# Three down projections by column thirds, with sums and norm per third, and a sixth and seventh weight buffer, in a decoder inference step

**Profiler page.** How to read it: one execution, slowest core, us unless ns; L and a number is a source line. 1 busy time by engine, 2 the same in 40 slices (tenths; PEclk the granted TensorE clock), 3 DMA queues, 4 the chain that set the end, 5 groups by cost and what they waited for, 6 DMA issues and landing times.

```text
span 2998.3 us, 42818 instructions
## 1 busy us (share of the span) xinstructions
PE 2837.8 (95%) x17040; PEld 2549.8 (85%) x17040; DVE 1463.8 (49%) x2015; ACT 550.5 (18%) x717; POOL 1524.7 (51%) x1593
## 2 busy tenths in 40 slices
PE   5999999999999999999878999998889999999997
PEld 4889999879999999999766666766669999999996
DVE  3433343364444444444765565655345544454445
ACT  3212121230000000001332323222221010000002
POOL 3443433275555555554644646454136656556554
PEclk9999999999999999999989999999889999999999
DMA  5341415132222222221100000002411111111111
GB/s 214 114 143 69 136 56 149 33 107 86 75 77 70 70 77 70 70 70 49 54 33 15 18 15 25 10 24 66 125 60 50 49 49 45 46 46 45 49 42 66
DMA packets 93754, 199.91 MB, mean 67 GB/s; under 512 B 25211, under 2 KB 52219, under 8 KB 92831
## 3 DMA queue, kind: packets, MB, share of 16 engines
q1 hardware_dynamic: 91026, 196.27, 20.3%
q10 hardware_dynamic: 2640, 2.44, 0.3%
HBM read 188.07 MB, written 10.61 MB: 66 GB/s over the span
## 4 chain that ended last, share of the span: by engine, by line
PE 86%; DVE 6%; SPq 2%; ACT 2%; POOL 1%; issue 1%; DMA 1%; POOLq 0%; DVEq 0%; ACTq 0%
PE ps L653 69%; PE ps L1873 4%; PE ps L1894 3%; PE ps L612 2%; PE ps L1846 1%; PE ps L1825 1%; PE ps L634 1%; SPq L2126 1%; SPq L2129 1%; DVE k_rest L2054 1%; PE ps L1265 1%; PE ps L1791 1%; SPq L2127 1%; PE ps L1255 1%; DMA ada_raw_start<-in_ada_units 1%
## 5 line engine op out<-in xcount | busy, mean ns | idle before, releaser
L563 POOL TENSOR_TENSOR w_hi<-w_raw,ones 128x256 fp32r<-128x256 f32 x684 | 519.7, 792 | 1035.4 <-PE ps L653 862.6
L568 POOL TENSOR_TENSOR w_lo<-w_raw,w_hi 128x256 fp32r<-128x256 f32 x684 | 630.0, 951 | 13.4
L653 PE MATMUL ps<-hn_head_f,w_hi 128*128 128x344 f32 x2112 | 452.6, 323 | 3.8 <-DVE hn_rest_f L806 3.7
L653 PE MATMUL ps<-hn_rest_f,w_hi 128*128 128x344 f32 x2112 | 449.5, 321 | 0.0
L653 PE MATMUL ps<-hn_head_f,w_lo 128*128 128x344 f32 x2112 | 447.0, 320 | 0.0
L653 PEld LDWEIGHTS ps<-hn_head_f,w_hi 128*128 128x128 f32 x2112 | 355.6, 189 | 16.8 <-issue 13.1
L653 PEld LDWEIGHTS ps<-hn_rest_f,w_hi 128*128 128x128 f32 x2112 | 358.3, 190 | 0.0
L653 PEld LDWEIGHTS ps<-hn_head_f,w_lo 128*128 128x128 f32 x2112 | 353.1, 188 | 0.0
L709 DVE SCALAR_TENSOR_TENSOR x<-ps,mod,x 128x688 f32<-128x688 f32 x208 | 194.3, 934 | 307.6 <-PE ps L653 307.6
L653 PE MATMUL ps<-h_head,w_hi 128*128 128x344 f32 x1056 | 225.3, 322 | 1.2 <-DVE h_rest L957 1.2
L653 PE MATMUL ps<-h_head,w_lo 128*128 128x344 f32 x1056 | 225.5, 322 | 0.0
(11 more groups left out here) (411 smaller groups left out, 4429.4 us busy)
## 6 DMA issues: line engine op xcount, KB each, us to landing
w_raw<-in_w_units SPq DMA_DIRECT2D x187, 512.0 KB, 3.5
ada_raw<-in_ada_units SPq DMA_DIRECT2D x96, 512.0 KB, 4.3
ada_raw_start<-in_ada_units SPq DMA_DIRECT2D x16, 512.0 KB, 15.1
x<-in_x SPq DMA_DIRECT2D x8, 516.0 KB, 6.4
row_bcast<-row_scratch SPq DMA_DIRECT2D x4, 1032.0 KB, 6.0
out_y<-y_tiles SPq DMA_DIRECT2D x8, 516.0 KB, 3.0
state_s<-in_state_C SPq DMA_DIRECT2D x4, 1024.0 KB, 8.1
out_C_sample<-state_s SPq DMA_DIRECT2D x4, 1024.0 KB, 10.5
```

The lines of the kernel that those rows point to most:

```text
L563: ins = pool.tensor_tensor(hi[s][:, k:k + 2, :], raw[u % 2][:, k:k + 2, :], ones[:, :].unsqueeze(1).to_broadcast([P, 2, P]), ALU.mult)
L568: ins = pool.tensor_tensor(lo[s][:, k:k + 2, :], raw[u % 2][:, k:k + 2, :], hi[s][:, k:k + 2, :].bitcast(F32), ALU.subtract)
L653: mm = nc.tensor.matmul(out(c), w, v[:, a:b], start=(first and p_ == 0), stop=(last and p_ == 2))
```

**Timings so far.**

| what | value |
|---|---|
| time, median of 3 (range) | 2998.24 us (2996.28 to 3007.17) |
| time of the profiled execution | 3000.44 us |
| its span | 2998.3 us |
| TensorE busy | 2837.8 us (95%) |
| VectorE, ScalarE, GpSimd busy | 1463.8, 550.5, 1524.7 us |
| mean granted TensorE clock | 0.971 |
| chain of waits: TensorE, VectorE, ScalarE, GpSimd | 86%, 6%, 2%, 1% |

**Computes.**

```python
for layer in range(DEPTH):                       # DEPTH = 2
    sh1, sc1, gt1, sh2, sc2, gt2 = ada_mod(c, w_ada[layer], b_ada[layer], 6)
    if layer == N_A:                             # N_A = 1
        ckv, kpe = shared_latent(x, c, pos, g_kv_in, ..., w_dkv, g_kv)
    hn = rms_norm(x, g_norm1[layer]) * (1 + sc1) + sh1
    mix = ...                                    # mLSTM (layer 0) or latent attention (layer 1), @ output weights
    x = x + gt1 * mix
    hn = rms_norm(x, g_norm2[layer]) * (1 + sc2) + sh2
    f, buf = conv_ffn(hn, conv_bufs[layer], w_up[layer], w_conv[layer], b_conv[layer], w_down[layer])
    x = x + gt2 * f
y = rms_norm(x, g_final)

def conv_ffn(h, buf, w_up, w_conv, b_conv, w_down):   # D_FF = 2816
    a, gt = jnp.split(h @ w_up, 2, axis=-1)
    conv = b_conv + causal depthwise conv, width 3, of a
    return (silu(conv) * gt) @ w_down, ...
```

**Modification.** The last down projection of the mLSTM and of both channel mixers (pe_tail) goes through its output by column thirds, the third with the samples first, all 8 feature tiles of a third before the next third; its pieces of one PSUM bank rotate through six banks, and the seventh takes the sums. VectorE's additions, ScalarE's squares, GpSimd's running sums, the sum over features, the root and the normed head and rest (or, at the end, y) are all done per third. The first two units of the block that follows are multiplied third by third, and their weights are loaded and split earlier, into buffers 1 and 4 or 6. Ada matmuls that stood ahead of FFN 0's first two units now stand behind them. In the mLSTM's first head, unit 2 goes to buffer 5, the two gate units run in an uneven order, the scratch rows are stored one step earlier, and the sample state is loaded before the broadcast rows. y is stored in six stores, four tiles of a third each.

```diff
-T_N1 = T_LAST + KT
-T_FF0 = T_N1 + 1
+T_FF0 = T_LAST
 TPF = 12
-FF_FILLS = 4 + 10 * TPF + 8
-T_N2 = T_FF0 + FF_FILLS
-T_DKV = T_N2 + 1
+FF_FILLS = 4 + 10 * TPF
...
+T_END = T_FF1 + FF_FILLS
+ORDER = (2, 0, 1)
+TAIL_M, TAIL_F0, TAIL_F1 = range(3)
...
+GATES_FIRST = [(0, 0), (1, 0), (0, 1), (1, 1), (0, 2), (1, 2), (0, 3), (0, 4), (1, 3), (0, 5), (0, 6), (1, 4),
+               (0, 7), (1, 5), (1, 6), (1, 7)]
...
     def ring(u):
 
         if u < U_LOOP + UPH:
-            return [0, 1, 0, 1, 0, 0, 1][u]
+            return [0, 1, 5, 0, 1, 0, 1][u]
         if u < U_LAST:
             return [4, 0, 3, 1, 0, 1, 0, 1][(u - U_LOOP) % UPH]
-        return [0, 3][u - U_LAST] if u < U_FF0 else (u - U_FF0) % 3
+        if u < U_FF0:
+            return [0, 3][u - U_LAST]
+        return {U_FF0: 1, U_FF0 + 1: 4, U_DKV + 1: 6}.get(u, (u - U_FF0) % 3)
...
+    def third(t):
+        a = ORDER[t] * CH
+        return a, a + CH, min(a + CH, SEQ)
+
+    def pe_third_sum(q, t, B):
+
+        pe, (a, b, _) = nc.tensor, third(t)
+        pe.wait_ge(third_acc, 21 * q + 7 * (t + 1))
+        if t == 0:
+            pe.wait_ge(third_ss, q + 1)
+        else:
+            pe.wait_ge(third_rstd, 3 * q + t)
+        pe.matmul(ps[:, 7, 0:CH], ones[:, :], B["acc"][:, a:b], start=True, stop=True).then_inc(third_sum, 1)
+
+    def pe_tail(q, us, T, tiles, tile_ready, B):
+
+        pe = nc.tensor
+        pe.wait_ge(w_split, max(us) + 1)
+        take(T)
+        take(T + 1)
+
+        def part(r, j):
+            a, b, _ = third(r // KT)
+            w, m, (xh, xl) = ring(us[j]), r % KT, tiles[j]
+            return products(lambda c: ps[:, r % 6, 0:CH], hi[w][:, m, :], lo[w][:, m, :], xh, xl, [(a, b)],
+                            j == 0, j == 1)
+
+        tile_ready(0)
+        for r in range(6):
+            part(r, 0)
+        tile_ready(1)
+        for r in range(6):
+            part(r, 1).then_inc(third_full, 1)
+        for r in range(6, 3 * KT):
+            pe.wait_ge(third_x, 3 * KT * q + r - 5)
+            part(r, 0)
+            part(r, 1).then_inc(third_full, 1)
+            if r == KT + 6:
+                pe_third_sum(q, 0, B)
+
+    def pe_up_two_thirds(q, u, T, xh, xl, B):
+
+        pe, s = nc.tensor, (ring(u), ring(u + 1))
+        pe.wait_ge(w_split, u + 2)
+        pe.wait_ge(third_x, 3 * KT * (q + 1))
+        pe.wait_ge(third_hs, q + 1)
+        for t in range(3):
+            a, b, _ = third(t)
+            for kt in range(KT):
+                pe.wait_ge(third_hn, 3 * KT * q + KT * t + kt + 1)
+                for g in range(2):
+                    mm = products(lambda c: slot(T + g)[:, ORDER[t], :], hi[s[g]][:, kt, :], lo[s[g]][:, kt, :],
+                                  xh[:, kt, :], xl[:, kt, :], [(a, b)], kt == 0, kt == KT - 1)
+                    if t == 2 and kt == KT - 1:
+                        mm.then_inc(full, 1)
+                if t == 0 and kt == 0:
+                    pe_third_sum(q, 1, B)
+                if t == 0 and kt == KT - 1:
+                    pe_third_sum(q, 2, B)
+
+    def pool_tail(q, B):
+
+        pool = nc.gpsimd
+        for t in range(3):
+            a, _, e = third(t)
+            for k in range(1, KT):
+                i = KT * t + k
+                pool.wait_ge(third_sq, 3 * KT * q + i + 1)
+                if k > 1:
+                    pool.wait_ge(third_acc, 21 * q + 7 * t + k - 1)
+                first = B["sq"][:, (i - 1) % 4, 0:e - a] if k == 1 else B["acc"][:, a:e]
+                pool.tensor_tensor(B["acc"][:, a:e], first, B["sq"][:, i % 4, 0:e - a], ALU.add)\
+                    .then_inc(third_acc, 1)
+
+    def act_tail(q, B, hnh, shift_tile):
+
+        act = nc.scalar
+
+        def square(t, m):
+            a, _, e = third(t)
+            i = KT * t + m
+            act.wait_ge(third_x, 3 * KT * q + i + 1)
+            if i >= 4:
+                act.wait_ge(third_acc, 21 * q + 7 * ((i - 4) // KT) + max(1, (i - 4) % KT))
+            act.activation(B["sq"][:, i % 4, 0:e - a], x[:, m, a:e], ACT.Square).then_inc(third_sq, 1)
+
+        def root(t):
+            a, b, _ = third(t)
+            act.wait_ge(third_sum, 3 * q + t + 1)
+            A.link(act.activation(B["acc"][:, a:b], ps[:, 7, 0:CH], ACT.Ln, scale=1.0 / D, bias=eps[:, 0:1]))
+            act.activation(B["acc"][:, a:b], B["acc"][:, a:b], ACT.Exp, scale=-0.5).then_inc(third_rstd, 1)
+
+        def head(i):
+            if hnh is None:
+                return
+            a, _, e = third(i // KT)
+            k = i % KT
+            act.wait_ge(third_xr, 3 * KT * q + i + 1)
+            act.activation(hnh[:, k, a:e], B["xr"][:, i % 4, 0:e - a], ACT.Identity,
+                           bias=mod[:, shift_tile + k, 0:1]).then_inc(third_hf, 1)
+
+        act.preload_act_table_set("natural_log_exp_and_others")
+        for m in range(KT):
+            square(0, m)
+        act.wait_ge(third_xs, q + 1)
+        act.activation(nsm[:, :, :], x[:, :, SEQ:NT], ACT.Square).then_inc(third_sqs, 1)
+        for m in range(KT):
+            square(1, m)
+        root(0)
+        for p in range(4):
+            square(2, 2 * p)
+            square(2, 2 * p + 1)
+            head(p)
+        for i in range(4, 3 * KT):
+            head(i)
+            if i == 5:
+                root(1)
+            if i == 13:
+                root(2)
+
+    def dve_tail(q, gate, B, S, norm=None):
+
+        dve = nc.vector
+
+        def add(t, m):
+            a, _, e = third(t)
+            r = KT * t + m
+            dve.wait_ge(third_full, 3 * KT * q + r + 1)
+            if e < a + CH:
+                dve.tensor_tensor(tmp[:, m, :], ps[:, r % 6, e - a:CH], mod[:, gate + m, 1:NC9], ALU.mult)
+            dve.scalar_tensor_tensor(x[:, m, a:e], ps[:, r % 6, 0:e - a], mod[:, gate + m, 0:1], x[:, m, a:e],
+                                     ALU.mult, ALU.add).then_inc(third_x, 1)
+
+        def scaled(i):
+            a, _, e = third(i // KT)
+            k = i % KT
+            if k == 0:
+                dve.wait_ge(third_rstd, 3 * q + i // KT + 1)
+            if norm is None:
+                dve.scalar_tensor_tensor(yb[:, k, a:a + CH], x[:, k, a:a + CH], gf[:, k:k + 1],
+                                         B["acc"][:, a:a + CH], ALU.mult, ALU.mult).then_inc(y_ready, 1)
+            else:
+                dve.scalar_tensor_tensor(B["xr"][:, i % 4, 0:e - a], x[:, k, a:e], amul[:, k, 0:1],
+                                         B["acc"][:, a:e], ALU.mult, ALU.mult).then_inc(third_xr, 1)
+
+        def rest(i):
+            if norm is None:
+                return
+            a, _, e = third(i // KT)
+            k = i % KT
+            dve.wait_ge(third_hf, 3 * KT * q + i + 1)
+            dve.scalar_tensor_tensor(norm["hnl"][:, k, a:e], B["xr"][:, i % 4, 0:e - a],
+                                     mod[:, norm["shift"] + k, 0:1], norm["hnh"][:, k, a:e].bitcast(F32),
+                                     ALU.add, ALU.subtract).then_inc(third_hn, 1)
+
+        def samples():
+            if norm is None:
+                return
+            hnh, hnl, shift = norm["hnh"], norm["hnl"], norm["shift"]
+            S.link(dve.tensor_tensor(nsm[:, :, :], x[:, :, SEQ:NT],
+                                     B["acc"][:, SEQ:NT].unsqueeze(1).to_broadcast([P, KT, NS]), ALU.mult))
+            S.link(dve.tensor_tensor(nsm[:, :, :], nsm[:, :, :], amul[:, :, 1:NC9], ALU.mult))
+            S.link(dve.tensor_tensor(nsm[:, :, :], nsm[:, :, :], mod[:, shift:shift + KT, 1:NC9], ALU.add))
+            S.link(dve.tensor_copy(hnh[:, :, SEQ:NT], nsm[:, :, :]))
+            dve.tensor_tensor(hnl[:, :, SEQ:NT], nsm[:, :, :], hnh[:, :, SEQ:NT].bitcast(F32),
+                              ALU.subtract).then_inc(third_hs, 1)
+
+        if norm is not None:
+            S.link(dve.scalar_tensor_tensor(amul[:, :, :], mod[:, norm["scale"]:norm["scale"] + KT, :], 1.0,
+                                            gn[:, norm["gain"], :].unsqueeze(2).to_broadcast([P, KT, NC9]),
+                                            ALU.add, ALU.mult))
+        for m in range(KT):
+            add(0, m)
+        dve.wait_ge(third_x, 3 * KT * q + KT)
+        dve.tensor_tensor(x[:, :, SEQ:NT], x[:, :, SEQ:NT], tmp[:, :, :], ALU.add).then_inc(third_xs, 1)
+        for m in range(KT):
+            add(1, m)
+            if m == 1:
+                dve.wait_ge(third_sqs, q + 1)
+                dve.tensor_reduce(B["acc"][:, SEQ:NT], nsm[:, :, :].rearrange("p k s -> p s k"),
+                                  AX.X, ALU.add).then_inc(third_ss, 1)
+        for p in range(4):
+            add(2, 2 * p)
+            add(2, 2 * p + 1)
+            scaled(p)
+            if p:
+                rest(p - 1)
+            if p == 1:
+                samples()
+        for i in range(4, 3 * KT):
+            scaled(i)
+            rest(i - 1)
+        rest(3 * KT - 1)
...
+        if last is not None:
+            nc.gpsimd.wait_ge(a_free, G_HEAD + GPH * HEADS)
```

(139 more changed lines are left out.)

103 lines of the change are left out of this document (48 added, 55 removed).

**Forecast.** The prediction took TensorE to bound the kernel nearly throughout, so only its waits count. Savings of 5.5 + 11 + 2.8 + 13 + 11 = 43 us, less 2 for dependencies between engines, gave 2957 us, range 2942 to 2974.

**Effect.** Change in run time: -0.37%.

| | before | after |
|---|---|---|
| time, median of 9 (range) | 2994.19 us (2986.92 to 3007.17) | 2984.16 us (2978.78 to 2991.68) |
| ratio to before, 95% interval | | 0.9963 (0.9947 to 0.998) |
| time of the profiled execution | 3000.44 us | 2980.71 us |
| span of it | 2998.3 us | 2978.7 us |
| mean granted TensorE clock | 0.971 | 0.971 |

The account below looks back on a forecast made before the run.

Parts of the forecast that it names:

- the three tails: Last down projections of the mLSTM, FFN 0 and FFN 1 with the norms or y behind them: forecast to save 38 us.
- The ada matmuls only move.: Behind the mLSTM: 4 us of ada matmuls only move; 27 us instead of 42 less 4 moved, 11 us saved.
- FFN 0's tail: Behind FFN 0: 18 matmuls on h tile 0 replace dummy ones, 2.8 us; shorter way to the queries' projection, 13 us.
- the early splits of the latent's units: Behind FFN 0, before the queries' projection: the split is hidden, part of the 13 us saved there.
- 24 normed pieces, an operation 0.40 to 0.57 us.: Behind the mLSTM's last add: 0.8 to 1.1 us per piece beside 0.95 us of matmuls, about 27 us with two sums.
- The end: Final down projection: matmuls end near 2974, twenty results of 0.45 us follow, store lands near 2987; 11 us saved.
- The small stores: End of the kernel: they drain slowly, part of the case for 3015 us; slower than before was given 0.02.
- The first head: Start of the mLSTM: a sixth buffer lets unit 2's split run under the gates, 5.5 us of 7.5 saved.
- The rival that the prediction named: VectorE-ScalarE-VectorE hand-over costs double per piece, 24 us more behind each of two blocks: 3015 us; slower given 0.02.

**Why the prediction was wrong.**

The direction was right, the size was not: 10 us came of 41, and 2984 us lies above the range of 2942 to 2974. In the traces the three tails (the last down projections with the norms behind them) gave 4.6 us where 38 were forecast. The main cause is a price that the forecast did not put on the moved ada matmuls: they cost 12.5 us of the missing 33, the largest single part.

- **"The ada matmuls only move."** This is the step that failed. The forecast took 4 us of ada matmuls out of the hole behind the mLSTM's tail and put them behind the next two units at no cost. But an ada load waits for a buffer that ada matmuls free. Moved, they came at 636 us, found two loads done and waited 7.7 us for later ones, with the weights of units 2 and 3 held up in the same queue (issued at 638.8 us, split at 652.0). Units 2 and 3 began 16.1 us behind the first two. So the stretch from the mLSTM's last down projection to FFN 0's loop grew from 93.3 to 98.8 us, where 82 were forecast. With the ada matmuls put back alone, it took 86.3 us, and the kernel 0.9911 of the time before (0.9889 to 0.9933) instead of 0.9963: that undo alone gained more than the whole change had. Of its 12.5 us, 9.4 were idle time of TensorE, and 3.1 were busy time of the same matmuls, at a mean granted clock of 0.93 instead of 0.88. Putting the weights ahead in the queue alone left the stretch at 99.3 us. Of the 4 us still missing with the ada matmuls back, 3.7 are one ada load that TensorE waits for.

- **FFN 0's tail: 13 + 2.8 us forecast, 3.8 measured.** The forecast called the early splits of the latent's units hidden. They are not, for GpSimd also adds up the squares, in order: two splits kept it busy from 1393.8 to 1406.0 us, while the first squares waited, and the first third's sum, its root and every normed piece came later. With those two splits cut to a quarter, this stretch took 77.5 instead of 82.5 us. The split of the third unit, right behind the sums, slows VectorE: its pieces take 1.04 to 1.09 us beside GpSimd and 0.57 us alone. With that split cut short the stretch took 80.7 us. The two were not cut together, and about 5 of the 12 missing us are not accounted for by a run. The trace has VectorE's pieces beside GpSimd's own sums before that, where they took up to 1.24 us; that these make up the 5 us is argued, not shown.

- **"24 normed pieces, an operation 0.40 to 0.57 us."** The size was off. A piece is a pair of operations on VectorE, and a pair costs 0.97 us with GpSimd idle and about 1.9 beside its splits; the forecast had 0.8 to 1.1 us. It got the upper figure by dividing a full-width operation beside GpSimd, 1.68 us, by three. But the neighbour's price did not shrink with the tile. At full width an operation took 1.20 us alone and 1.68 beside the splits, 0.48 more; a third started every 0.49 us alone and every 0.96 beside them, 0.47 more. The forecast also assumed that pieces keep pace from the tail's end on. In the kernel after TensorE stands still for 4.6 us behind the mLSTM's tail, by the profile for VectorE's last addition. That is a symptom: with all additions first it waited 5.6 us for the samples' norm instead, and the stretch grew by 2.5 us. VectorE is busy with hardly a gap from the first normed piece to the last (600.3 to 632.8 us).

- **The end: 11 us forecast, 6.3 measured.** The step held and two terms were small. From 2962.2 to 2974.8 us VectorE makes 21 pieces of y in 12.6 us, where 20 in 9 were forecast: up to 1.14 us each while GpSimd still adds, until 2966.1 us, and 0.49 after it. And TensorE's last matmuls ended 25.2 us behind the last up projection, where 24.3 were forecast; the tail began 1.6 us late, behind VectorE's last h tile. The small stores are no trouble: the span ends 3.9 us behind the last piece, as before (3.8).

- **The first head: 5.5 us forecast, 10 measured, of which 5.8 are its own.** The forecast expected 5.5 us from splitting unit 2 earlier. The split, 7.5 us on the chain before, is gone from it; what stands there now is VectorE's gate rows, from 74.3 to 98.9 us, with TensorE busy beside them. TensorE's idle time up to the second head fell from 39.7 to 33.9 us, so the size was right. The other 4 us are the same matmuls in less busy time, 143.3 instead of 147.6 us, at a mean granted clock of 0.96 instead of 0.93; in other runs with the same new first head they took up to 149.5 us.

So the 10 us that the change did bring are, by the traces, nearly 6 of the first head and nearly 5 of the three tails, which were +5.5, -3.8 and -6.3 us. The times do not separate the two: with the first head's part alone the kernel took 2986.09 us, 0.9965 of before (0.995 to 0.9979), against 0.9963 for everything together, but at a mean granted clock of 0.975 against 0.971. How much of that run's gain is clock stays open.

The rival that the prediction named, a normed piece that costs double, was half there: operations did double, yet only beside GpSimd, and it was the order of the ada matmuls that took the largest share.

**What to carry to other kernels.**

Before a piece of work is moved out of a hole in the critical engine, look at what its buffers gate: a load that waits for it stops every later load in the same queue, and the move then costs a load's latency each time instead of nothing. Where two streams share an in-order engine (splits and sums on GpSimd here), "hidden" has to be said of that engine's own order, at the moment when its results are first wanted. A finer cut of a dependent chain wins only up to the sum of the work on its slowest helper; count that sum before the latency. Take its rate beside its neighbours from operations of the new size: what a neighbour costs was paid here once per operation, so three small ones paid it three times.

**What the runs showed of the hardware.**

**VectorE and GpSimd slow each other on operands in SBUF.** A scalar_tensor_tensor of a third (336 or 344 columns) in fp32 took 0.57 us alone and 1.04 to 1.09 us beside GpSimd's tensor_tensor, changed within 0.3 us of GpSimd's stop, and did so earlier when GpSimd stopped earlier. The splits lost too: four operations took 3.76 us beside VectorE and 2.83 us elsewhere. The additions, which take one operand from PSUM, stayed at 0.58 us with GpSimd busy. Both engines at that time, from 1430.8 us on in the kernel after (start us, us, what; the second line is one of VectorE's pieces among them):

```profile
1430.80 3.88 POOL L584 TENSOR_TENSOR w_hi<-w_raw,ones 128x256 fp32r<-128x256 f32 x4
1432.09 1.04 DVE L1011 SCALAR_TENSOR_TENSOR xr_l<-x,norm_mul,acc_l 128x336 f32<-128x336 f32 x1
```

The Trainium skill, page "SBUF — State Buffer", section "SBUF: two separate sides", says that a VectorE instruction with two SBUF inputs and a GpSimd operation that reads SBUF share a pair of ports, that the one that starts first has it for its whole instruction, and that the other one blocks. By that rule the two alternate, and the traces agree: a piece starts every 0.96 us beside GpSimd and every 0.49 us alone, and one of GpSimd's splits every 0.94 to 0.99 us beside VectorE and every 0.70 alone. But a turn of both is shorter than the two alone, 0.49 + 0.70 = 1.19 us, so by the measurement they overlap for part of it. What a turn beside the splits costs VectorE did not depend on its own length: 0.47 us for a third, 0.48 us (1.68 against 1.20) for a full tile.

**The granted clock moves the time of unchanged code by as much as this change does.** The stretch of the mLSTM from the second head to the last down projection, in two runs with the same code there (busy time of each engine, then the granted TensorE clock, DMA share and GB/s), first with the ada matmuls put back, then with the weights loaded ahead:

```profile
183.24:583.40 400.16, 387.59 (x2424) 357.85 (x2425) 140.27 (x277) 85.15 (x171) 137.22 (x189) 0.98 0.35 101
```

```profile
176.88:586.48 409.60, 397.06 (x2424) 367.16 (x2425) 139.97 (x277) 85.28 (x171) 137.38 (x189) 0.95 0.34 99
```

It took 400.2 us at a mean granted clock of 0.98 and 409.6 us at 0.95, with the same matmuls and TensorE idle for 12.6 and 12.5 us. So a single profile of each kernel can overstate or hide some 9 us here; the stretch around a tail, on the other hand, came out alike in every kernel that had the same code in it (82.5 us from FFN 0's last up matmul to the queries' projection, and 82.5 and 83.1 us in the two kernels that changed only what happens behind the mLSTM's tail).
